# Fourteen units of the second input projection as seven pairs of seven block products

**Trace summary.** The page is one execution under the profiler, slowest core; times in us unless marked ns, Lnnn a source line. Parts: engine busy times, 40 slices in busy tenths (PEclk is TensorE's granted clock), DMA queues, the critical chain, the costliest instruction groups (busy, mean ns, idle before and its releaser), DMA issues.

```text
span 2308.3 us, 29200 instructions
## 1 busy us (share of the span) xinstructions
PE 2254.4 (98%) x10818; PEld 1868.1 (81%) x10818; DVE 1619.5 (70%) x1974; ACT 792.1 (34%) x1068; POOL 1109.7 (48%) x853
## 2 busy tenths in 40 slices
PE   7999999999999999999999999899999999999998
PEld 5678888888888899887878888788888887779886
DVE  7899999986778454546686666777777601578777
ACT  4312242123333356222343333443443102444423
POOL 4236553333323256333478888898885433300130
PEclk9999999999999999999999999999999999999999
DMA  4121223533332422444244444744431311431231
GB/s 155 37 83 64 64 91 113 166 134 117 110 128 83 128 74 61 151 159 150 101 167 152 151 151 150 279 174 153 155 119 51 137 55 37 119 126 47 66 110 73
DMA packets 92560, 267.71 MB, mean 116 GB/s; under 512 B 8785, under 2 KB 25305, under 8 KB 87193
## 3 DMA queue, kind: packets, MB, share of 16 engines
q1 hardware_dynamic: 75376, 200.04, 26.4%
q10 hardware_dynamic: 17064, 66.08, 8.1%
HBM read 183.51 MB, written 81.80 MB: 115 GB/s over the span
## 4 chain that ended last, share of the span: by engine, by line
PE 91%; DVE 5%; ACT 1%; issue 1%; DMA 1%; SPq 0%; ACTq 0%; DVEq 0%
PE pair L1113 44%; PE pair L1453 25%; PE pair L1610 4%; PE pair L1361 3%; PE pair L1579 2%; PE pair L1566 1%; PE pair L1131 1%; PE pair L1339 1%; PE pair L1281 1%; PE pair L1328 1%; PE pair L1330 1%; DVE tsp L2661 1%; PE pair L1555 1%; PE pair L1552 1%; PE pair L1554 1%
## 5 line engine op out<-in xcount | busy, mean ns | idle before, releaser
L1113 PE MATMUL pair<-actA,w_hi 128*128 128x512 f32 x2016 | 624.1, 391 | 2.1 <-issue 2.1
L1113 PEld LDWEIGHTS pair<-actA,w_hi 128*128 128x128 f32 x2016 | 377.5, 188 | 80.8 <-ACT sq L1748 2.9
L1113 PE MATMUL pair<-actA,w_lo 128*128 128x512 f32 x1008 | 392.9, 390 | 0.0
L947 POOL TENSOR_TENSOR pad<-pad 128x1 f32<-128x1 f32 x111 | 31.5, 284 | 707.4 <-PE pair L1113 619.8
L1453 PE MATMUL pair<-tring,wsp 128*128 128x512 f32 x1344 | 307.5, 391 | 7.2 <-DVE tring L2734 5.7
L1453 PEld LDWEIGHTS pair<-tring,wsp 128*128 128x128 f32 x1344 | 253.1, 189 | 61.3 <-issue 8.0
L951 POOL TENSOR_TENSOR w_lo<-raw,w_hi 128x1024 fp32r<-128x1024 f32 (+1 forms) x111 | 258.0, 2324 | 8.9
L1113 PEld LDWEIGHTS pair<-actA,w_lo 128*128 128x128 f32 x1008 | 189.7, 188 | 39.9
L1453 PE MATMUL pair<-tsp,wsp 128*128 128x512 f32 x768 | 184.0, 391 | 4.1 <-DVE tsp L2661 2.0
L2702 DVE TENSOR_TENSOR xB<-pair,xB 128x1024 f32<-128x1024 f32 x112 | 136.4, 1220 | 71.2 <-PE pair L1453 70.9
L2389 DVE MAX8 top<-pen 128x8 f32<-128x384 f32 (+5 forms) x192 | 171.7, 894 | 6.4
(11 more groups left out here) (412 smaller groups left out, 4380.1 us busy)
## 6 DMA issues: line engine op xcount, KB each, us to landing
raw<-w_in SPq DMA_DIRECT2D x80, 512.0 KB, 3.6
wraw<-w_pair SPq DMA_DIRECT2D x32, 1024.0 KB, 7.3
staged<-hid_d SPq DMA_DIRECT2D x56, 512.0 KB, 3.4
proj<-stage ACTq DMA_DIRECT2D x40, 512.0 KB, 2.7
hid_d<-hsum SPq DMA_DIRECT2D x16, 1024.0 KB, 5.0
gates<-proj ACTq DMA_DIRECT2D x18, 512.0 KB, 5.2
raw<-w_out SPq DMA_DIRECT2D x16, 512.0 KB, 3.6
hid_d<-hid SPq DMA_DIRECT2D x16, 512.0 KB, 2.8
```

Of the source, the lines that this page charges most:

```text
L1113: last = nc.tensor.matmul(pair[par][:, cols], w[:, slot, wk], x[:, cols], start=(k == 0 and i == 0), stop=(k == kt - 1 and i == 2))
```

**Timings so far.**

- median of 3 runs: 2309.0 us (2306.97 to 2311.6)
- span of the profiled execution: 2308.3 us
- PE busy: 2254.4 us, 98% of the span
- PE weight load busy: 1868.1 us, 81%
- DVE busy: 1619.5 us, 70%
- POOL busy: 1109.7 us, 48%
- ACT busy: 792.1 us, 34%
- second input projection: 1776.7 to 1990.1 us of the span

**Reference program.**

```
h = x @ w_in                       # 1024 tokens x 1024  @  1024 x 2368
x_q, x_kv, k_rope_raw, gate_a, u_pool, gate_b = split(h, (512, 256, 64, 512, 512, 512))
q  = rms_norm(x_q,  q_norm_g)  @ w_uq        # to 4 heads of 128 + 64
kv = rms_norm(x_kv, kv_norm_g) @ w_ukv       # to 4 heads of 128 + 128
...
y_a = attention(q, kv, rope(k_rope_raw)) * silu(gate_a)
y_b = (windowed_means(u_pool) - u_pool) @ pool_w * pool_scale * silu(gate_b)
x = layer_norm(alpha * x + concat(y_a, y_b) @ w_out)
```

**Modification.** The five units of `u_pool` and the rotary key stay as they were and now come first. The other fourteen become seven pairs (q = 0 to 6: `gate_b` twice, `x_q` twice, `x_kv`, `gate_a` twice). A pair is made by seven products P1 to P7 (49 "runs") of 12 matmuls each, with 128x512 outputs. Four of the seven use sums of two to four weight blocks, made by POOL in the raw weights of the pair, and four use sums of blocks of x, made once by DVE and split by ACT and DVE. Some results are used twice, so ACT copies three of the seven partial sums out of PSUM (`fp_copy`), and DVE takes the other four (`fp_take`), adding to those copies. The residual x is written to DRAM earlier, since DVE now overwrites it. `xq`, `xkv`, `gb`, the squares, `kr`, `q2st` and the angles get other places; `posi` is read a second time; the silu of the gates is made over two tiles at a time (`fp_gate`). The roots of the latents stay in PSUM.

```diff
+FP_ORDER = ("P1", "P5", "P6", "P2", "P7", "P3", "P4")
+FP_RAW = ("P1", "P2", "P4")
+FP_SUM = ("P5", "P6", "P7", "P3")
+FP_COPIED = ("P1", "P5", "P6")
+FP_TAKEN = ("P2", "P7", "P3", "P4")
...
+        def fp_bank(r):
+            q, p = fp_run(r)
+            a, half = {"P2": (1, 0), "P5": (1, 1), "P3": (1, 1)}.get(p, (0, q % 2))
+            return pair[a][:, half * HALF:(half + 1) * HALF]
...
# SP
+            def load_fp(q):
+                for a in range(2):
+                    if q == 0:
+                        sp.wait_ge(w_split, FIRST["in2"] + 4 + a)
+                    else:
+                        sp.wait_ge(fp_summed, FP_SUMMED_0 + 4 * q)
+                        sp.wait_ge(fp_raw_lo, FP_RAW_LO_0 + 3 * q - 1 + a)
+                    sp.dma_start(raw[:, a, :], t["w_fp"][2 * q + a]).then_inc(fp_in[a], 16)
...
# POOL
+            for q in range(N_FP):
+                fp_sum(q, "P5")
+                fp_sum(q, "P6")
+                fp_lo(q, "P5")
+                fp_lo(q, "P6")
+                fp_sum(q, "P7")
+                fp_sum(q, "P3")
+                fp_lo(q, "P7")
+                fp_lo(q, "P3")
...
# PE
-            products(FIRST["in2"] + 1, 13, 8, hB, lB)
+            products(FIRST["in2"] + 1, 3, 8, hB, lB)
...
+            def fp_product(r):
+                q, p = fp_run(r)
+                if p in FP_RAW:
+                    pe.wait_ge(fp_raw_lo, FP_RAW_LO_0 + fp_count(r, FP_RAW))
+                else:
+                    pe.wait_ge(fp_sum_lo, FP_SUM_LO_0 + fp_count(r, FP_SUM))
...
+                if p in FP_COPIED[1:] or p == "P7":
+                    pe.wait_ge(fp_copied, FP_COPIED_0 + 3 * q + {"P5": 0, "P6": 1, "P7": 3}[p])
...
+                if p == "P4":
+                    pe.wait_ge(fp_taken, FP_TAKEN_0 + 4 * q + 2)
...
+                for k in range(4):
+                    wk = slice(k * P, (k + 1) * P)
+                    for m, (wp, xp) in enumerate(((0, 0), (0, 1), (1, 0))):
+                        mm = nc.tensor.matmul(out, w[:, wp, wk], fp_x(p, xp, k), start=(fresh and k == 0 and m == 0),
+                                              stop=(k == 3 and m == 2), skip_group_check=True)
...
+            for r in range(FP_RUNS):
+                fp_product(r)
+                if r == 20:
+                    pool_products()
+                if r == 34:
+                    latent_mean("xq", "mean512")
+                if r == 41:
+                    latent_mean("xkv", "mean256")
...
# query_unit
+                if u < 2:
+                    pe.wait_ge(fp_taken, FP_TAKEN_0 + 4 * N_FP)
...
# ACT
+                if k == 2:
+                    tx_part(0)
+                    tx_part(1)
+                    fp_weight_hi(0)
+                if k == 3:
+                    tx_part(2)
+                    tx_part(3)
+                    fp_weight_hi(1)
+                    fp_weight_hi(2)
+            fp_weight_hi(3)
+            for r in range(FP_RUNS):
+                if fp_run(r)[1] in FP_COPIED:
+                    fp_copy(r)
+                if r + 4 < FP_RUNS:
+                    fp_weight_hi(r + 4)
+                if r in (8, 15, 43):
+                    fp_gate({8: 0, 15: 1, 43: 5}[r])
+                if r in (23, 30):
+                    for g in range(2):
+                        act.wait_ge(fp_mm, FP_MM_0 + 22)
+                        latent_square("xq", 2 * (r == 30) + g, XQ[2 * (r == 30) + g])
+                if r == 36:
+                    for g in range(2):
+                        latent_square("xkv", g, by_half(xkv[:, g, :]))
+                    latent_root("xq", 4)
+                if r == 42:
+                    his(0, XQ_HI, XQ, (nrm, NT + 1))
+                if r == 43:
+                    latent_root("xkv", 6)
+                if r == 45:
+                    his(0, [xkv_hi[:, g, :] for g in range(2)], [xkv[:, g, :] for g in range(2)], (nrm, NT + 5))
...
# DVE
+            tx_sums()
+            for i in range(4):
+                tx_low(i)
+            fp_raw_low(0)
+            pool_sum(0, 0)
+            pool_mean(0)
+            pieces = [(g, d) for g in range(1, 4) for d in range(g + 2)]
+            for r in range(FP_RUNS):
+                if fp_run(r)[1] in FP_TAKEN:
+                    fp_take(r)
+                if r + 3 < FP_RUNS and fp_run(r + 3)[1] in FP_RAW:
+                    fp_raw_low(r + 3)
+                if r < len(pieces):
+                    g, d = pieces[r]
+                    if d <= g:
+                        pool_sum(g, d)
+                    else:
+                        pool_mean(g)
+                if 22 <= r < 26:
+                    pool_out(r - 22)
+                if 30 <= r < 33:
+                    add_square("xq", r - 29)
+                if r == 37:
+                    add_square("xkv", 1)
+                    dve.wait_ge(rstd_ok, 12)
+                if 37 <= r < 41:
+                    latent_norm("xq", XQ[r - 37], "q_norm_2", r - 37)
+                if r == 41:
+                    latent_free("xq", 8)
+                if 43 <= r < 47:
+                    low(base + r - 43, XQ_LO[r - 43], XQ[r - 43], XQ_HI[r - 43])
+                if r == 45:
+                    dve.wait_ge(rstd_ok, 13)
+                    for g in range(2):
+                        latent_norm("xkv", by_half(xkv[:, g, :]), "kv_norm_2", g)
+                    latent_free("xkv", 9)
+                if r == 47:
+                    for g in range(2):
+                        low(base + 4 + g, xkv_lo[:, g, :], xkv[:, g, :], xkv_hi[:, g, :])
```

More of the change, by code:

```diff
@@ new lines, in pool_products @@
+            def pool_products():
+                for g in range(4):
+                    key = ("pool", g)
+                    pe.wait_ge(pooled_ok, g + 1)
+                    wait_room(pe, key)
+                    for half in range(2):
+                        cols = slice(half * HALF, (half + 1) * HALF)
+                        mm = nc.tensor.matmul(mpair(key)[:, cols], poolw[:, g, :], u2[:, g, cols],
+                                              start=True, stop=True)
+                    mm.then_inc(R(key), 1)
@@ new lines, in _, with query_unit @@
+            pe.wait_ge(pos_in, 48)
+            for r in range(FP_RUNS):
[6 more added lines that the diff above has]
+                    latent_mean("xkv", "mean256")
+            def query_unit(u):
+                n = FIRST["uq"] + u
+                slot, first = u // 2 % 2, u % 2 * 4
+                pe.wait_ge(w_split, n + 1)
+                pe.wait_ge(unit_out[n % 2], n // 2)
+                if u < 2:
+                    pe.wait_ge(fp_taken, FP_TAKEN_0 + 4 * N_FP)
+                for k in range(4):
+                    if u == 0:
+                        pe.wait_ge(lo_ok, base + k + 1)
+                    wk = slice((first + k) * P, (first + k + 1) * P)
+                    for half in range(2):
+                        for i, (w, x) in enumerate(((w_hi, XQ_HI), (w_hi, XQ_LO), (w_lo, XQ_HI))):
+                            mm = nc.tensor.matmul(pair[n % 2][:, half * HALF:(half + 1) * HALF], w[:, slot, wk],
+                                                  x[k][:, half, :], start=(k == 0 and i == 0), stop=(k == 3 and i == 2))
+                mm.then_inc(unit_mm, 1)
@@ L1517, in _ @@
+            for u in range(N_UQ):
+                query_unit(u)
             pe.wait_ge(lo_ok, base + 6)
@@ new lines, in fp_gate, with latent_square @@
+            def fp_gate(q):
+                act.wait_ge(fp_taken, FP_TAKEN_0 + 4 * q + 4)
+                both = gb[:, 2 * q:2 * q + 2, :] if q < 2 else u2[:, 2 * (q - 5):2 * (q - 5) + 2, :]
+                nc.scalar.activation(both, both, ACT.Silu).then_inc(fp_silu, 1)
+            def latent_square(key, g, src):
+                act.wait_ge(fp_taken, FP_TAKEN_0 + 4 * {"xq": 2 + g // 2, "xkv": 4}[key] + 4)
+                if key == "xkv":
+                    act.wait_ge(squares_used, STAT_BASE["xq"] + 3)
+                dst = squared(STAT_BASE[key] + g)
+                nc.scalar.activation(by_half(dst), src, ACT.Square).then_inc(squares, 1)
@@ L2152, in _ @@
+            for k, n in enumerate(range(FIRST["in2"], FIRST["uq"])):
+                read_unit(n, n % 2, n // 2, u2[:, k, :] if k < 4 else kr[:, :], ACT.Copy)
+                if k == 1:
                     act.wait_ge(trig_in, 2)
@@ new lines, in add_square, with latent_norm @@
+            def add_square(key, g):
+                c = STAT_BASE[key] + g
+                total = squared(STAT_BASE[key])
+                dve.wait_ge(squares, c + 1)
+                if g > 1:
+                    dve.wait_ge(squares_used, c - 1)
+                V.tensor_tensor(total, total, squared(c), ALU.add).then_inc(squares_used, 1)
+            def latent_norm(key, x, gain, g):
+                V.scalar_tensor_tensor(x, x, SM(gain, g), by_half(mpair(stat_key(key))[:, :]), ALU.mult, ALU.mult) \
+                 .then_inc(nrm, 1)
@@ L2906, in _ @@
```

(2 more changed lines are left out.)

341 lines of the change are left out of this document (225 added, 116 removed).

**Estimate beforehand.** PE, busy for 98% of the span, was taken to bound the kernel. -19.0 + 2.0 + 2.0 + 4.7 + 10.5 + 0 = +0.2 us on the median of 2309.0 gave 2309.2 us, range 2300 to 2317.

**Effect.** The edit hardly moved the run time (+0.18%).

The kernel after takes 2314.05 us (median of 13 runs) against 2309.0 (median of 13 runs of before): a ratio of 1.0018, 95% interval 1.001 to 1.0025. It is slower by 0.18%, within the 0.2% that the prediction called no change. One of the 13 runs took 10940.93 us and is left out of the ratio; the median of the other twelve is 2313.4. The profiled execution has a span of 2312.3 us, 4.0 more than before.

The account below looks back on a forecast made before the run.

Parts of the forecast that it names:

- matmuls removed: In the stage, 672 matmuls become 588; the 84 that go at 0.2267 us each save 19.0 us.
- entry: At run 0, PE waits for DVE's low half of the weights, with one POOL collision: 2.0 us late.
- pair 1: P7 waits for ACT's copy of P6, queued behind a late POOL sum's cast and the first gate: 2.0 us.
- pooling products: The pooling products on PE were taken to cost what they did before.
- pair 5: P7 waits 3.2 us for the copy of P6 behind the root of x_q, plus 1.5 for the clock: 4.7.
- pair 6 and query unit: ACT's gate, root and copy delay P7, DVE's queue delays the queries: first query unit 10.5 us late (8 to 12).
- behind the stage: After the runs, an earlier rope against a second position load, a cast and gate 6: 0, between -2 and +2 us.
- The clock term: In pair 5, half clock over the seven matmuls behind P7's wait adds 1.5 us; 0 if the clock holds.
- Pile-ups cost less: Rival: ACT's waits in pairs 1, 5 and 6 and the entry cost less, some 2301 us; chance 0.24 for this side.
- The weights' chain sets the pace: Rival: loading and summing each pair's raw weights exceeds its 2 us of slack, 2315 or 2326 us; chance 0.16.
- Late handoffs: Rival: DVE is behind in the sums of x, run 0 waits 5 us or more, 2314 us; chance 0.10.

Follow-up runs that it names:

- run 0: Not a follow-up: the first of the 49 products of 12 matmuls, P1 of the first pair (q = 0); in the kernel after it waits 1.91 us.
- The experiment: Kernel after, with DVE making the low half of run 0's weights behind two of the four low parts of x; one run, 2311.2 us.
- the three with several runs: Single edits of the kernel after: root of x_q a run later 0.9998, the tail rearranged 0.9975, gates 0 and 1 two runs later 1.0000, as ratios to before.
- the first four together: Kernel after with the root of x_q later, the tail rearranged, gates two runs later and run 0's weights earlier; 2295.63 us, ratio 0.9941 to before.
- the tail rearranged: Kernel after, in pair 6: root of x_kv behind the copy of P6, gate 5 behind all runs, DVE's scalings and low parts later; ratio 0.9975.
- the kernel with the changed entry: Kernel after, with run 0's low weights made on DVE ahead of the last two low parts of x; one run, 2311.2 us.
- the last three kernels: Kernel after with the first four together (0.9941), then also one table load per root (0.9932), then also windowed means in two of three runs (0.992).

**Why the prediction was right, and where it only came out right.**

| term of the sum, us | predicted | measured | how |
|---|---|---|---|
| matmuls removed | -19.0 | -19.0 | 84 fewer, same pace |
| entry | 2.0 | 1.9 | run 0 begins 52.68 after the stage; its five units take 50.79 |
| pair 1 | 2.0 | 5.2 | P5 1.05 and P7 2.56 late, clock 1.6 |
| pooling products | 0 | 0.4 | their wait |
| pair 5 | 4.7 | 3.3 | wait 2.98, restart 0.3, no clock |
| pair 6 and query unit | 10.5 | 11.4 | 1994.98 - 1964.60, less 19.0 |
| behind the stage | 0 | -0.9 | 317.3 for 318.2 |
| ahead of it | 0 | 1.3 | not shown to be of the change |
| rest | | 0.4 | |
| sum | 0.2 | 4.0 | |

**Removed, entry.** The pace held, and the entry went step by step as written: ACT's two high parts 3.71 us, DVE's low parts 4.50, the weights 1.76 beside POOL, a collision as assumed. (The terms as written, 1828.7 + 1.0 - 1827.5, make 2.2; 2.0 was taken.) The experiment showed that a wait moved from there comes half back at P4 of pair 0. The prediction didn't ask what DVE's queue does then.

**Pair 1 is the term that was mis-sized**, by 3.2 us. Its mechanism, the late sum and the gate ahead of the copy, is shown from both sides (gate moved, means left out). P7 was 2.56 late, and the sum in the prediction gives 2.6; 0.6 was taken off toward the case in which POOL is undisturbed. Two parts were missing. P5, the pair's first product on sums, waits for POOL too (1.05 late). The prediction gave that chain 2 us of slack. 1.2 of them went to POOL's first three operations, 5.1 us for 3.9: the slower ones were used only for P7. The larger part, 1.7, went earlier, to DVE's queue. The pair began at 1830.63, so DVE could take P2 at 1841.5 and took it at 1843.28, behind the windowed means; only then does it make the low half for which the next load of raw weights waits:

```profile
1843.28 0.69 DVE L3142 TENSOR_TENSOR gb<-pair,gb 128x512 f32<-128x512 f32 x1
```

With the means spread, P5's wait of 1.00 was gone. And the clock was let fall only behind the waits of 3 us and above, since the row for it was one of 4.98 us; it fell behind 2.25.

**Pair 5.** The wait is 2.98 for 3.2 predicted, for the reason given. The clock term (1.5) wasn't paid in after. It was in the kernel without the means: 0.54 over three us behind the same 2.98. So the clock's term is real and doesn't come every time.

**Pair 6.** ACT went through its queue as it was counted: P7 began 17.3 us after the pair (17.8 predicted). The queries began at 30.4 (29.5). The clock was dearer than predicted: 2.7 us at or near half clock behind this wait, where the prediction has P7 alone at half clock, from 17.8 to 22.1 for 2.7 us of work, 1.6.

**Behind.** -0.9, within its bounds. No run separates its parts.

**The rivals.** *Pile-ups cost less*: no. *The weights' chain sets the pace*: no in the pairs 2 to 5, where the slack was measured as 1.5 and 1.9 us in two of them and nothing waited, but for 0.78 us yes in pair 1. *Late handoffs*: 1.9, not 5. The forecast's mechanism held. The median lies 1.05 us above the prediction's own range of 2305 to 2313 and within its 2300 to 2317. That it fell within 0.2% owes something to luck: errors of both signs, 3.2 in pair 1 against 1.4 in pair 5.

**Left open.** Whether the clock falls behind a wait of 2 to 3 us differs between executions, and nothing that I ran settles on what it hangs.

**What to carry to other kernels.**

When products are saved in a stage that PE bounds, what is saved is paid out again by every helper whose queue is in the old order: walk each queue in program order, and put nothing long (a gate, a root) ahead of a short copy that PE waits for. A wait of 2 us can cost nearly 4, by the clock that falls behind it. Remove all such waits before judging the scheme: one at a time the edits left the kernel between 0.25% faster and as fast as before (the three with several runs), the first four together made it 0.6% faster, and with the table load and the spread means it was 0.8%. And where two engines both work in SBUF, do the slack twice, with the undisturbed durations and with those of the collision, for the first product that waits and not only for the worst.

**What the runs showed of the hardware.**

**The clock behind short waits.** Run 0 waits 1.91 us in after and in five of the experiments, the same wait at the same place. In after the clock stayed at 1.00 behind it; in those with the root moved, the tail rearranged, the gates moved, and the single table load it went to 0.59, 0.60, 0.58 and 0.59 over three us, and without the means to 0.50, some 1.7 us each time. Behind 2.25 us before P7 of pair 1 it fell in after (0.51), behind 2.02 to 2.04 us there in the kernels with the root moved, the tail rearranged and the single table load (0.53, 0.52, 0.53), and not behind 2.25 in the kernel with the changed entry:

```profile
1862.99:1865.99 3.00, 3.00 (x13) 2.49 (x14) 2.79 (x5) 0.90 (x2) 0.00 (x0) 1.00 0.20 29
```

Behind waits of up to 1.84 us in the last three kernels it never fell. Behind the 2.98 us of pair 5 it fell in one kernel of the five that have that wait.

**Collisions of POOL and DVE** go up to 3.25 us for a POOL operation of 1.3, where it ran beside DVE's low part of 128x2048 and the one of 128x512 behind it; the prediction had 2.3 as the most:

```profile
1826.73 3.25 POOL L1211 TENSOR_TENSOR fsp<-wsum_a,fsp 128x512 fp32r<-128x512 f32 x1 [2.79 <-ACT fsp L2338]
```
